# One transformer layer on eight cores: the last three query blocks and the output projection in plain fp32

## The chip, the cores and the metric

One Trainium2 chip, eight cores on two dies (cores 0 to 3 and 4 to 7), all running the same program on their own 64 of 512 rows. The time is device microseconds of the slowest core. Engines: TensorE (PE: matmuls; PEld: its weight loads), VectorE (DVE), ScalarE (ACT), GpSimd (POOL) and SyncE (SP), which issues nearly all loads. Each core has 16 DMA engines.

## The reference

One layer: RMS norm, one input projection, three kinds of attention, output projection with residual, RMS norm, a gated MLP with a causal depthwise convolution of width 3, residual.

```python
h = rms_norm(x, norm1_g[l])
proj = h @ w_in[l]
aq, ak, av, bq, bk, bv, cq, ck, cv, ciq, cik, ciw = jnp.split(proj, SPLIT_POINTS, axis=-1)
...
o = jnp.concatenate([oa.reshape(B, L, A_V), ob.reshape(B, L, B_Q), oc.reshape(B, L, C_Q)], axis=-1)
x = x + o @ w_out[l]
h = rms_norm(x, norm2_g[l])
g, u = jnp.split(h @ w_up[l], 2, axis=-1)
g = causal_dwconv(g, conv_w[l], conv_b[l])
x = x + (jax.nn.gelu(g, approximate=False) * u) @ w_down[l]
```

Width 2048, feed-forward width 5632, 16 heads of 128: heads 0 to 3 are group A (differential), 4 to 11 group B (window), 12 to 15 group C (top 128 keys).

## The kernel before

**Rows.** Each core computes its own 64 rows (`OWN`) and, for the convolution, the two rows ahead of them, the halo: `ROWS` = 66. Keys and values are computed for all rows that the core needs.

**Weights stream.** All weights come in tiles of 256 x 512 numbers (512 KB; 4 KB in each partition), 368 in all, in a fixed order: 72 of `w_in` (blocks ckv and iq interleaved, then ak, av, aq, bkv, cq, bq0, bq1, eight tiles each), 32 of `w_out` (tiles 72 to 103), 176 of `w_up` (from tile 104), 88 of `w_down`. Tiles are counted from 0 here. A tile goes into a slot of SBUF. `free` is the list of slots, unrolled when the program is built: 19 slots from the start, and more (`more_slots`) as places in SBUF are done with. A load waits on `pair_done`, the count of tiles that TensorE has finished, for the tile that used its slot last. SyncE issues the loads in order, so a load that waits holds up all behind it.

**Rounded matmuls.** For `w_in` and `w_out`, fp32 accuracy is made of three fp32r matmuls: a step `split` has ScalarE copy the weights rounded (`w_hi`, a ring of `HI_RING` = 5 tiles), VectorE takes the difference (`w_lo`, in the slot itself), four tiles ahead (`AHEAD`). The activations are split in the same way (`acts_hi`, `acts_lo`; for `w_out` `oT_hi`, `oT_lo`). `three` then does hi x hi, hi x lo, lo x hi (L1137 to L1139); a query block or a `w_out` tile is six of them with 66 columns of activations as weights of the array (`rows_pair`).

**Plain matmuls.** The MLP uses the loaded fp32 tile as it is. The gate half of `w_up` has 66 columns (L1216). The up half and `w_down` need own rows alone: `two_halves` (L1146 to L1153) puts the first 128 inputs in columns 0 to 63 and the second 128 in columns 64 to 127, and a matmul with `fold` adds the halves later. In the sum of squares at the start (L1268) four matmuls lie in four groups of 32 columns.

**Order.** `program_steps` writes one order for all engines: `("mm", i, part)` for each tile, and beside it the attention, at times given in tiles (`put(at, ...)`, the list `slots` for scores, softmax, transposes and values of each head). Every engine runs its own instructions of that list in order and waits on semaphores. Ends of use that free slots are constants in tiles (`A_END`, `C_END`, `SOFT_END` and so on). `w_out` goes group by group for groups A and C, then column by column; after each column `oevac` adds the residual, `xturn` transposes it for the MLP.

**In the MLP** each of 11 blocks (`SUPER`) has eight gate tiles, then eight up tiles; gate rows are scaled (`gevac`), transposed (`gturn`), convolved, passed through gelu, multiplied with the folded up rows (`uturn`, `gate`).

Of the kernel before, what the change touches and what calls it, by code (L numbers as in the profile page):

```python
# [18 lines left out]
F32 = mybir.dt.float32  # L19
F32R = mybir.dt.float32r  # L20
# [83 lines left out]
Q_BANK = {"iq": 7, "aq": 7, "cq": 7, "bq0": 0, "bq1": 3}  # L104
# [35 lines left out]
def program_steps():  # L140
# [24 lines left out]
    for name, norm, scale, turn in (("aq", 40.25, 41.75, 42.5), ("cq", 57.5, 60, 62.5), ("bq0", 64.75, 67.5, 71.5), ("bq1", 72.25, 75.5, 77.25)):  # L165
# [12 lines left out]
    for n, load, parts in ((0, B_HALF_END, (46, 47)), (1, B_HALF_END, (48, 49)), (2, 54.5, (58, 59)), (3, 60, (63, 64)),  # L178
                           (4, 67.5, (71,)), (5, 71.25, (75,))):
# [4 lines left out]
    slots = [50, 52.75, 55.5, 58.25, 60.5, 62, 63, 64.5, 66.25, 68, 69.75, 71.25, 72.5, 73.75, 75, 76.25, 77.5, 79, 80, 81, 82, 83,  # L184
             84, 85]
# [18 lines left out]
    put(UP_AT + 3.5, ("root2",))  # L204
    put(UP_AT + 6, ("dup",))
# [12 lines left out]
    def prepared(i):  # L218

        if i >= UP_AT:  # L220
            return []
# [10 lines left out]
    for i in range(TILES):  # L232
        if i + AHEAD < TILES:
            steps += prepared(i + AHEAD)
        for q in range(4):
# [4 lines left out]
            if q == 3:  # L240
# [14 lines left out]
def shared_uses(steps):  # L255
# [3 lines left out]
    one = {"ss", "rstd1q", "iw", "kturn", "ikturn", "qturn", "index", "turn", "values", "oturn", "xturn", "dup", "gturn", "uturn", "dfold"}  # L259
# [12 lines left out]
def trunk_kernel(nc, xT, xq, w_ckv, w_in, w_out, w_up, w_down, par_in, conv_in, lam_in, sinks_in, far_in, rel_bias, one_hot,  # L272
# [53 lines left out]
    late_at = place(2 * OT_RING * 4 * ROWS * 4)  # L326
    ident = tensor("ident", [P], F32, place(P * 4))
# [22 lines left out]
    rstd2g, rstd2_dup = column("rstd2g", 1), column("rstd2_dup", 1)  # L350
# [32 lines left out]
    for name, quarter_list in (("av", (0, 1, 4, 5)), ("bq1", (3, 7))):  # L383
# [10 lines left out]
    last_use |= {a: OUT_BEGIN for a in early_slots}  # L394
# [42 lines left out]
    oT_hi = tensor("oT_hi", [OT_RING, 4, ROWS], F32R, late_at)  # L437
    oT_lo = tensor("oT_lo", [OT_RING, 4, ROWS], F32R, late_at + OT_RING * 4 * ROWS * 4)
# [21 lines left out]
    split_slots = list(dict.fromkeys(slot_of[:UP_AT]))  # L460
# [13 lines left out]
    masks_loaded, resid_loaded = sem("masks_loaded"), sem("resid_loaded")  # L474
# [22 lines left out]
    o_evac, o_hi_ready, oT_ready = sem("o_evac"), sem("o_hi_ready"), sem("oT_ready")  # L497
# [6 lines left out]
    def emptied(step, part):  # L504
# [111 lines left out]
    def _(pool):  # L616
# [18 lines left out]
        for t, value in ((ident, 0.0), (fold, 0.0), (reverse, 0.0), (flip, 0.0), (ones, 1.0), (share, COL_GROUPS / P), (minus_half, -0.5), (mean_sq, 0.0)):  # L635
# [5 lines left out]
        for base in (0, -OWN, OWN):  # L641
            diagonal(fold[:], P, base, -1)
            settle()
        nc.gpsimd.memset(top8[:], 0.0).then_inc(consts, 1)

        def inverse_root(out_ap, sums, n, ready):

            rows, cols = sums.shape
            scratch = mean_sq[0:rows, 0:cols]
            linked(nc.gpsimd.tensor_scalar(scratch, sums, 1.0 / n, EPS, ALU.mult, ALU.add))  # L650
            settle()
            nc.gpsimd.tensor_tensor(out_ap, scratch, minus_half[0:rows, 0:cols], ALU.pow).then_inc(ready, 1)
# [5 lines left out]
        for step in steps:  # L658
# [59 lines left out]
            elif kind == "resid":  # L718

                pool.wait_ge(pair_done, SOFT_END)  # L720
                pool.dma_start(resid[0:ROWS, :], xq).then_inc(resid_loaded, 16)

                pool.dma_start(conv_par[:], conv_in).then_inc(conv_loaded, 16)
            elif kind == "root2":
                pool.wait_ge(ss2_summed, 1)
                inverse_root(rstd2[0:ROWS, :], ss2_sum[0:ROWS, :], D, rstd2_ready)

    @block.scalar
    def _(act):
# [5 lines left out]
        for step in steps:  # L735
# [27 lines left out]
            elif kind == "evac":  # L763
                b = step[1]
                name, _, tiles = W_IN_BLOCKS[b]
                last = LAST_OF[b] + 1
                if tiles is None:
# [8 lines left out]
                    else:  # L776
                        copy(natq[0:ROWS, :], acc, in_evac, rstd1q[0:ROWS, :])
# [21 lines left out]
            elif kind in ("knorm", "qnorm", "onorm"):  # L799
# [65 lines left out]
            elif kind == "oturn":  # L865
                f = GROUPS[step[1]][0]
                act.wait_ge(shared_full, shared_value)
                copy(oT_hi[:, step[1] % OT_RING], heads4(shared), o_hi_ready, par[:, PA_SUB:PA_SUB + 1] if f == 0 else 1.0)
            elif kind == "osquare":
# [4 lines left out]
                nc.scalar.activation(natq[0:ROWS, :], resid[0:ROWS, c * BLK:(c + 1) * BLK], ACT.Square,  # L874
# [594 lines left out]
```

## Time and profile before

| | us |
|---|---|
| median of 3 runs (683.63 to 684.83) | 684.61 |
| the profiled execution | 687.76 |
| its span on the slowest core (core 0) | 685.9 |
| spans of the eight cores | 678.4 to 685.9 |
| TensorE busy | 636.1 |
| VectorE busy | 232.7 |
| ScalarE busy | 221.4 |
| loads | 198.49 MB, mean 289 GB/s |

The profiled execution is 1.9 us longer than its span, and 3.15 us longer than the median of the runs. The granted clock of TensorE is 0.995 or more on every core. A busy TensorE says little, since the ends of matmuls are modelled; the spacing of their starts says more. An fp32 matmul stands in the rows as two records, its two parts, an fp32r matmul as one.

### The profile page before, as it was taken

Reading aid. Unit: us, or ns where it says so; the run is one execution under the profiler, and the core shown is the slowest. Engines: PE = TensorE matmul, PEld = TensorE weight load, DVE = VectorE, ACT = ScalarE, POOL = GpSimd, SP = SyncE. Lnnn points to the kernel's source line nnn. Section 1 sums busy time; section 2 is a strip of 40 time slices with the busy share of each in tenths; the row PEclk is TensorE's granted clock in tenths of the full one; section 3 lists DMA queues with packets and bytes.
Section 4 is the critical chain, followed back from the end, with each engine's and each line's share of the span. In section 5 each row is a group of like instructions: output and inputs, shape, how many; then the busy total and the mean of one; then the engine's idle time right before and its main releaser. Section 6 shows DMA issues by size and latency. Waiting matters only on the chain.

```text
span 685.9 us, 7058 instructions; the slowest of 8 cores (678.4 to 685.9 us)
## 1 busy us (share of the span) xinstructions
PE 636.1 (93%) x2660; PEld 319.5 (47%) x2660; DVE 232.7 (34%) x418; ACT 221.4 (32%) x381; POOL 58.2 (8%) x73
## 2 busy tenths in 40 slices
PE   5999999999997999999999999999999998676776
PEld 4778878886854666663333333333333332111111
DVE  3665347876478768770111001110111010000000
ACT  5866235237376778851111101110111010000000
POOL 2010000300364431000000000000000000000000
PEclk9999999999999999999999999999999999999999
DMA  7999522266996899999999999999999999999994
GB/s 229 300 311 340 199 93 92 77 223 215 321 315 189 258 294 333 317 346 331 323 345 332 325 344 321 337 340 320 336 337 329 333 330 327 337 335 321 347 312 161
DMA packets 60667, 198.49 MB, mean 289 GB/s; under 512 B 6950, under 2 KB 13878, under 8 KB 60568
## 3 DMA queue, kind: packets, MB, share of 16 engines
q1 hardware_dynamic: 60042, 196.47, 86.7%
q0 software_dynamic: 592, 1.58, 1.3%
q8 instruction: 21, 0.34, 0.2%
q14 instruction: 12, 0.10, 0.1%
HBM read 197.46 MB, written 0.57 MB: 289 GB/s over the span
## 4 chain that ended last, share of the span: by engine, by line
PE 70%; DMA 19%; DVE 5%; SPq 2%; ACT 2%; issue 1%; ACTq 0%; DVEq 0%
PE bank L1216 22%; DMA w_raw<-in_w_down 17%; PE bank L1152 13%; PE bank L1137 9%; PE bank L1138 9%; PE bank L1139 9%; DVE w_lo L942 3%; DMA x_raw<-in_xT 2%; SPq L586 2%; PE bank L1378 1%; ACT w_hi L731 1%; PE bank L1352 1%; PE bank L1239 1%; PE bank L1334 1%; DVE soft L1039 1%
## 5 line engine op out<-in xcount | busy, mean ns | idle before, releaser
L1216 PE MATMUL bank<-w_raw,x2T 128*66 128x512 f32 x352 | 155.4, 594 | 0.0
L942 DVE TENSOR_TENSOR w_lo<-w_raw,w_hi 128x1024 fp32r<-128x1024 f32 (+1 forms) x104 | 123.9, 1204 | 58.1 <-ACT w_hi L731 57.9
L731 ACT ACTIVATE w_hi<-w_raw 128x1024 fp32r<-128x1024 f32 (+1 forms) x104 | 106.2, 1031 | 52.7 <-PE bank L1139 49.2
L1152 PE MATMUL bank<-w_raw,gated 128*64 128x512 f32 x352 | 92.4, 621 | 31.0 <-DMA w_raw<-in_w_down 29.3
L1137 PE MATMUL bank<-w_hi,acts_hi 128*128 128x512 f32 (+2 forms) x304 | 119.6, 393 | 1.1 <-DVE w_lo L942 1.1
L1138 PE MATMUL bank<-w_lo,acts_hi 128*128 128x512 f32 (+2 forms) x304 | 115.8, 381 | 0.0
L1139 PE MATMUL bank<-w_hi,acts_lo 128*128 128x512 f32 (+2 forms) x304 | 115.4, 380 | 0.0
L1216 PEld LDWEIGHTS bank<-w_raw,x2T 128*66 128x66 f32 x352 | 47.3, 138 | 97.4 <-issue 97.2
L1152 PE MATMUL bank<-w_raw,x2T 128*64 128x512 f32 x352 | 80.4, 598 | 0.0
L1108 DVE SCALAR_TENSOR_TENSOR conv<-bank,conv_par,conv 128x64 f32<-128x64 f32 x88 | 18.9, 278 | 159.1 <-ACT conv L891 158.7
L1152 PEld LDWEIGHTS bank<-w_raw,gated 128*64 128x64 f32 x352 | 20.1, 137 | 102.0 <-DMA w_raw<-in_w_down 80.0
L1137 PEld LDWEIGHTS bank<-w_hi,acts_hi 128*128 128x128 f32 (+1 forms) x304 | 54.0, 178 | 21.7 <-issue 6.2
L1139 PEld LDWEIGHTS bank<-w_hi,acts_lo 128*128 128x128 f32 (+1 forms) x304 | 53.7, 177 | 14.9 <-issue 0.6
L1138 PEld LDWEIGHTS bank<-w_lo,acts_hi 128*128 128x128 f32 (+1 forms) x304 | 54.1, 178 | 13.1 <-issue 1.3
L731 ACT ACTIVATE g_nat<-bank,rstd2g 66x512 f32<-66x512 f32 x11 | 7.5, 685 | 153.7 <-PE bank L1216 153.7
L1152 PEld LDWEIGHTS bank<-w_raw,x2T 128*64 128x64 f32 x352 | 23.3, 136 | 47.4 <-issue 46.6
L1124 DVE TENSOR_TENSOR resid<-bank,resid 64x512 f32<-64x512 f32 (+1 forms) x5 | 2.9, 577 | 124.0 <-PE bank L1384 124.0
L731 ACT ACTIVATE d_nat<-bank 128x512 f32<-128x512 f32 (+1 forms) x5 | 2.5, 511 | 124.7 <-PE bank L1152 124.7
L1137 PE MATMUL bank<-w_hi,oT_hi 128*66 128x512 f32 x64 | 26.4, 413 | 0.0
L1138 PE MATMUL bank<-w_lo,oT_hi 128*66 128x512 f32 x64 | 25.2, 393 | 0.0
L1139 PE MATMUL bank<-w_hi,oT_lo 128*66 128x512 f32 x64 | 25.2, 393 | 0.0
L1120 DVE TENSOR_TENSOR gated<-bank,gelu_g 128x256 f32<-128x256 f32 x11 | 4.7, 425 | 53.2 <-PE bank L1378 53.2
(172 smaller groups left out, 434.4 us busy)
## 6 DMA issues: line engine op xcount, KB each, us to landing
w_raw<-in_w_up SPq DMA_DIRECT2D x176, 512.0 KB, 18.8
w_raw<-in_w_down SPq DMA_DIRECT2D x87, 512.0 KB, 19.3
w_raw<-in_w_in SPq DMA_DIRECT2D x64, 512.0 KB, 11.8
w_raw<-in_w_out SPq DMA_DIRECT2D x32, 512.0 KB, 8.1
x_raw<-in_xT SPq DMA_DIRECT2D x7, 512.0 KB, 11.4
w_raw<-in_w_ckv SPq DMA_DIRECT2D x8, 328.0 KB, 11.6
resid<-in_xq POOLq DMA_DIRECT2D x1, 528.0 KB, 9.7
x_raw<-in_xT SPq DMA_DIRECT2D x2, 256.0 KB, 5.7
```

What stands on the lines that cost most here:

```text
L586: sp.dma_start(w_raw[slot_of[i]][:, :, 0:width(i)], src).then_inc(raw_in[slot_of[i]], 16)
L731: ins = nc.scalar.activation(dst, src, ACT.Copy, scale=scale)
L942: v.tensor_tensor(w_lo[slot][:, :, 0:m], w_raw[slot][:, :, 0:m], wide(w_hi[:, i % HI_RING, :, 0:m]), ALU.subtract).then_inc(lo_ready, 1)
L1039: v.tensor_tensor_reduce(s, bank[b][0:ROWS, 0:keys], biases, 1.0, first, ALU.add, ALU.min, neg_max[0:ROWS, c]).then_inc(logits_ready, 1)
L1108: ins = v.scalar_tensor_tensor(conv[:, j, :], window, cp[:, tap:tap + 1], conv[:, j, :], ALU.mult, ALU.add)
L1137: nc.tensor.matmul(o, l_hi, r_hi, start=start, stop=False)
L1138: nc.tensor.matmul(o, l_hi, r_lo, start=False, stop=False)
L1139: return nc.tensor.matmul(o, l_lo, r_hi, start=False, stop=stop)
L1152: ins = nc.tensor.matmul(bank[b][OWN * k:OWN * (k + 1), :], lhs(k), w_raw[slot_of[i]][:, k, :], start=first, stop=last)
L1216: ins = nc.tensor.matmul(bank[b][0:ROWS, :], x2T[:, 2 * j + part, :], w_raw[slot_of[i]][:, part, :], start=j == 0 and part == 0, stop=j == ...
L1239: ins = nc.tensor.transpose(bank[b][:, j * ROWS:(j + 1) * ROWS], src[0:ROWS, j * P:(j + 1) * P], ident[0:ROWS, 0:ROWS])
L1334: nc.tensor.matmul(bank[b][0:ROWS, 0:keys.shape[-1]], qT[r, f, :], keys, start=True, stop=True).then_inc(shared_full, 1)
```

## The change

- The blocks cq, bq0 and bq1 (tiles 48 to 71) and all of `w_out` use the loaded fp32 weights as they are: no `split` for tiles from 48 (`KEYS_END`) on. Activations are plain too: `xq_own` (VectorE adds `acts_hi` and `acts_lo` of the 66 rows once) and `oT`, `oT_pad`.
- A tile is now `own_and_halo`: own rows in two column halves of one bank, then the halo rows in two of the four column groups of another bank; even tiles use groups 0 and 1, odd ones 2 and 3, and the halves are begun in alternating order. For `w_out` the halo of output column c is shifted by zeros (`oT_pad`), so that one bank takes all four columns as eight rows.
- VectorE adds the halves and groups: for a query block in `evac` (six operations, before: one copy on ScalarE), for `w_out` in `oevac` (two adds) and `ohalo` (four adds). The norm's scale moves from the copy into the square and into `qscale`.
- The halo goes through the second norm by itself: `x_halo` is loaded in four pieces by POOL, then `ohalo`, `hturn`, `hsum`, `root2h`, `flag`.
- In the MLP the eight up tiles come first, then the eight gate tiles; `uturn`, `gelu` and `gate` follow the gate tiles.
- Slots: four of the five tiles of the rounded ring become slots at tile 48, the fifth keeps `oT` and becomes one at `UP_AT`; quarters 3 and 7 of the activations become slots at tile 49, before in two steps with bq1. The slot that `late_at` gave ends at `XQ_BEGIN` = 45.
- Times in `put`, `slots` and the constants are set anew.

```diff
-Q_BANK = {"iq": 7, "aq": 7, "cq": 7, "bq0": 0, "bq1": 3}
+Q_BANK = {"iq": 7, "aq": 7}
+ROW_BLOCKS = {"cq": (0, 7), "bq0": (1, 2), "bq1": (7, 3)}
+OUT_BANKS, OUT_HALO = (0, 1, 2, 7), 3
...
-INDEX_END, A_END, OUT_BEGIN, C_END, C_SOFT_END, NAT_END, SOFT_END = 32, 64, 69, 71, 74, 78, 86
+INDEX_END, XQ_BEGIN, A_END, C_END, C_SOFT_END, NAT_END, SOFT_END = 32, 45, 62, 70, 73, 79, 86
...
     def prepared(i):
 
-        if i >= UP_AT:
+        if i >= KEYS_END:
             return []
...
-    for name, quarter_list in (("av", (0, 1, 4, 5)), ("bq1", (3, 7))):
+    for name, quarter_list in (("av", (0, 1, 4, 5)),):
...
-                         (UP_AT, slots(hi_at, hi_at + HI_RING * TILE))):
+                         (KEYS_END, slots(hi_at + TILE, hi_at + HI_RING * TILE)),
+                         (KEYS_END + 1, [a for q in (3, 7) for a in slots(acts_at + q * QUARTER, acts_at + (q + 1) * QUARTER)]),
+                         (UP_AT, slots(hi_at, hi_at + TILE))):
...
+            elif kind == "evac" and W_IN_BLOCKS[step[1]][0] in ROW_BLOCKS:
+                name = W_IN_BLOCKS[step[1]][0]
+                own, halo = (bank[b] for b in ROW_BLOCKS[name])
+                edge = natq[OWN:ROWS, :]
+                dve.wait_ge(q_turned, q_norms.index(step[1]))
+                dve.wait_ge(pair_done, LAST_OF[step[1]] + 1)
+                linked(v.tensor_copy(natq[0:OWN, :], own[0:OWN, :]))
+                linked(v.tensor_copy(edge, halo[0:HALO, :]))
+                settle()
+                linked(v.tensor_tensor(natq[0:OWN, :], own[OWN:, :], natq[0:OWN, :], ALU.add))
+                for g in range(1, COL_GROUPS):
+                    first = P // COL_GROUPS * g
+                    ins = v.tensor_tensor(edge, halo[first:first + HALO, :], edge, ALU.add)
+                    if g < COL_GROUPS - 1:
+                        linked(ins)
+                        settle()
+                ins.then_inc(rows_evac, 1)
...
+        def own_and_halo(i, banks, turn, first, opens_halo, last, closes_halo, own_of, halo_of):
+
+            own, halo = (bank[b] for b in banks)
+            loaded(i, 0)
+            odd = turn % 2
+            for k in (1, 0) if odd else (0, 1):
+                nc.tensor.matmul(own[OWN * k:OWN * (k + 1), :], own_of(k), w_raw[slot_of[i]][:, k, :], start=first, stop=last)
+            for k in range(2):
+                stationary = halo_of(k)
+                at = P // COL_GROUPS * (2 * odd + k)
+                ins = nc.tensor.matmul(halo[at:at + stationary.shape[-1], :], stationary, w_raw[slot_of[i]][:, k, :], start=opens_halo, stop=closes_halo)
+            ins.then_inc(pair_done, 1)
...
     for s in range(SUPER):
-        at = UP_AT + 2 * PAIRS * s + PAIRS
+        at = UP_AT + 2 * PAIRS * (s + 1)
         put(at + 1.25, ("gturn", s))
         put(at + 2, ("conv", s))
+        put(at + 3, ("uturn", s))
         put(at + 4, ("gelu", s))
-        put(at + PAIRS + 0.75, ("uturn", s))
-        put(at + PAIRS + 1, ("gate", s))
+        put(at + 4.5, ("gate", s))
```

TensorE, in block cq around the first scores of a group A head (`kT_a`). Before, each tile is six matmuls; here stand the second half of the second tile and the third tile, with the scores between its two halves:

```order
L1137 MATMUL bank<-w_hi,acts_hi 66x512
L1138 MATMUL bank<-w_lo_203,acts_hi 66x512
L1139 MATMUL bank<-w_hi,acts_lo 66x512
L1137 MATMUL bank<-w_hi,acts_hi 66x512
L1138 MATMUL bank<-w_lo_204,acts_hi 66x512
L1139 MATMUL bank<-w_hi,acts_lo 66x512
L1334 MATMUL bank<-kT_a,qT 66x512 x2
L1137 MATMUL bank<-w_hi,acts_hi 66x512
L1138 MATMUL bank<-w_lo_204,acts_hi 66x512
L1139 MATMUL bank<-w_hi,acts_lo 66x512
```

The second to fourth tile of cq in the changed program (`xq_own` are the plain activations; 64 columns are own rows, 2 the halo):

```order
L1250 MATMUL bank<-w_raw_158,xq_own 64x512 x2
L1254 MATMUL bank<-w_raw_158,xq_own 2x512 x2
L1250 MATMUL bank<-w_raw_159,xq_own 64x512 x2
L1254 MATMUL bank<-w_raw_159,xq_own 2x512 x2
L1454 MATMUL bank<-kT_a,qT 66x512 x2
L1250 MATMUL bank<-w_raw_160,xq_own 64x512 x2
L1254 MATMUL bank<-w_raw_160,xq_own 2x512 x2
```

Six matmuls of one width have become two pairs of two widths, and attention stands between whole tiles.

VectorE, in the same stage, between the scores of the first and second heads. Before, low parts of the weights stand among the attention's operations:

```order
L942 TENSOR_TENSOR w_lo_193<-w_raw_144,w_hi 128x1024 [waits hi_ready]
L942 TENSOR_TENSOR w_lo_206<-w_raw_157,w_hi 128x1024 [waits hi_ready]
L982 TENSOR_TENSOR nat<-nat,k_rstd 128x256 [waits k_rstd_ready]
L1048 RECIPROCAL inv_sum<-row_sum 66x2 [waits exp_ready]
L1051 TENSOR_SCALAR ratio<-inv_sum,row_sum,neg_lam 66x1 [waits dve_chain]
L1054 SCALAR_TENSOR_TENSOR soft_93<-soft_93,ratio 66x512 [waits dve_chain]
L1039 ISA soft_94,neg_max<-bank,bias_89 66x512 [waits shared_full,tables_ready]
```

In the changed program, a little later, at the end of block cq:

```order
L1005 COPY natq<-bank 64x512 [waits pair_done,q_turned]
L1006 COPY natq<-bank 2x512
L1008 TENSOR_TENSOR natq<-bank,natq 64x512 [waits dve_chain]
L1011 TENSOR_TENSOR natq<-bank,natq 2x512
L1011 TENSOR_TENSOR natq<-bank,natq 2x512 [waits dve_chain] x2
L1120 RECIPROCAL inv_sum<-row_sum 66x2 [waits exp_ready]
L1123 TENSOR_SCALAR ratio<-inv_sum,row_sum,neg_lam 66x1 [waits dve_chain]
L1126 SCALAR_TENSOR_TENSOR soft_95<-soft_95,ratio 66x512 [waits dve_chain]
```

The low parts are gone from VectorE's list, and the folding of the query block stands in it once per block.

## Rows read from the trace of the kernel before

**Rows 1.** The page: the span, and two lines of its forty slices.

```profile
span 685.9 us, 7058 instructions; the slowest of 8 cores (678.4 to 685.9 us)
...
DMA  7999522266996899999999999999999999999994
GB/s 229 300 311 340 199 93 92 77 223 215 321 315 189 258 294 333 317 346 331 323 345 332 325 344 321 337 340 320 336 337 329 333 330 327 337 335 321 347 312 161
```

**Rows 2.** Busy time by stretch: each engine's, then clock, DMA share, GB/s.

```profile
205.00:215.00 10.00, 7.32 (x30) 3.93 (x29) 9.45 (x18) 6.19 (x13) 0.81 (x1) 0.83 0.74 241
215.00:225.00 10.00, 9.19 (x54) 5.72 (x52) 8.43 (x15) 8.10 (x17) 8.43 (x8) 1.00 0.57 170
225.00:235.00 10.00, 9.82 (x56) 6.64 (x56) 6.61 (x9) 6.26 (x11) 3.40 (x5) 1.00 0.68 229
...
192.00:308.70 116.70, 111.15 (x578) 69.14 (x576) 92.57 (x146) 86.54 (x158) 34.03 (x35) 0.99 0.91 295
308.70:679.50 370.80, 339.79 (x1196) 105.77 (x1194) 27.13 (x107) 37.69 (x83) 0.76 (x2) 1.00 0.99 329
```

**Rows 3.** Waits of SyncE's queue, 192 to 308.7 us: total, times, longest.

```profile
SPq L586 <- PE bank L1139: 86.2, 49, 5.6
```

**Rows 4.** Timeline of TensorE in w_out: start, duration, instruction; twelve matmuls apart.

```profile
291.84 0.39 PE L1137 MATMUL bank<-w_hi,oT_hi 128*66 128x512 f32 x1
...
294.61 0.40 PE L1137 MATMUL bank<-w_hi,oT_hi 128*66 128x512 f32 x1
```

**Rows 5.** Timeline of TensorE: one head of group A, of C, of B.

```profile
215.15 0.41 PE L1239 MATMUL bank<-ident,soft 66*128 66x66 f32 x4
...
217.38 1.09 PE L1352 MATMUL bank<-v_a,pT 128*66 128x128 f32 x8 [0.81 <-ACT pT L731]
218.22 0.48 PE L1137 MATMUL bank<-w_hi,acts_hi 128*66 128x512 f32 x1
...
242.37 0.44 PE L1239 MATMUL bank<-ident,soft 66*128 66x66 f32 x4 [0.76 <-DVE inv_sum L1061]
242.65 1.02 PE L1334 MATMUL bank<-kT_c,qT 128*66 128x512 f32 x2
...
244.30 0.48 PE L1137 MATMUL bank<-w_hi,acts_hi 128*66 128x512 f32 x1
...
266.79 0.28 PE L1239 MATMUL bank<-ident,soft_b 66*128 66x66 f32 x2
...
267.70 0.48 PE L1137 MATMUL bank<-w_hi,oT_hi 128*66 128x512 f32 x1
```

**Rows 6.** Groups by line: count, busy us, mean ns, idle before; the stage, VectorE and ScalarE.

```profile
L942 DVE TENSOR_TENSOR w_lo<-w_raw,w_hi 128x1024 fp32r<-128x1024 f32 x52 | 63.4, 1237 | 18.7 <-ACT w_hi L731 18.7
L731 ACT ACTIVATE w_hi<-w_raw 128x1024 fp32r<-128x1024 f32 x52 | 54.3, 1054 | 7.6 <-PE bank L1139 7.0
...
L1080 DVE TENSOR_TENSOR resid<-bank,resid 66x512 f32<-66x512 f32 x4 | 2.7, 683 | 0.8 <-DMA resid<-in_xq 0.5 <-PE bank L1139 0.3
```

**Rows 7.** Timeline of TensorE: plain fp32 in quarters, in halves, with 66 columns.

```profile
17.70 1.06 PE L1268 MATMUL bank<-x_sq,share 128*32 128x512 f32 x8
18.69 0.42 PE L1137 MATMUL bank<-w_hi,acts_hi 128*128 128x328 f32 x1
...
323.05 1.94 PE L1152 MATMUL bank<-w_raw,x2T 128*64 128x512 f32 x8
324.92 0.47 PE L1239 MATMUL bank<-ident,g_nat 66*128 66x66 f32 x4
...
333.27 12.18 PE L1216 MATMUL bank<-w_raw,x2T 128*66 128x512 f32 x28
345.38 1.08 PE L1152 MATMUL bank<-w_raw,x2T 128*64 128x512 f32 x4
```

**Rows 8.** Loads issued from 85 to 132 us: count, size, median us to landing.

```profile
w_raw<-in_w_in SPq DMA_DIRECT2D x8, 512.0 KB, 3.4
```

More of the change, by code:

```diff
@@ L177, in program_steps @@
     put(31.5, ("hide",))
-    for n, load, parts in ((0, B_HALF_END, (46, 47)), (1, B_HALF_END, (48, 49)), (2, 54.5, (58, 59)), (3, 60, (63, 64)),
-                           (4, 67.5, (71,)), (5, 71.25, (75,))):
+    for n, load, parts in ((0, B_HALF_END, (46, 47)), (1, B_HALF_END, (48, 49)), (2, 52.5, (57, 58)), (3, 56.75, (62, 63)),
+                           (4, 66, (71,)), (5, 69.25, (75,))):
         put(load, ("bias_load", n))
@@ L633, in diagonal @@
                                            pattern=[[step, n]], channel_multiplier=1))
-        for t, value in ((ident, 0.0), (fold, 0.0), (reverse, 0.0), (flip, 0.0), (ones, 1.0), (share, COL_GROUPS / P), (minus_half, -0.5), (mean_sq, 0.0)):
+        for t, value in ((ident, 0.0), (fold, 0.0), (reverse, 0.0), (flip, 0.0), (ones, 1.0), (share, COL_GROUPS / P), (minus_half, -0.5), (mean_sq, 0.0), (pick, 0.0)):
             linked(nc.gpsimd.memset(t[:], value))
@@ L643, in _ @@
             settle()
+        for c in range(COLS):
+            diagonal(pick[:], HALO, -HALO * c, -1)
+            settle()
         nc.gpsimd.memset(top8[:], 0.0).then_inc(consts, 1)
@@ L1193, in mm @@
             elif i < UP_AT:
+                if part:
+                    return
                 f, c = OUT_TILES[i - OUT_AT]
-                if part == 0:
-                    pe.wait_ge(oT_ready, HEAD_ORDER.index(f) // 4 + 1)
                 m = HEAD_ORDER.index(f)
-                def product(k, hi, lo, start, stop):
-                    rows = (slice(None), m // 4 % OT_RING, m % 4 + k)
-                    return three(bank[c][0:ROWS, :], oT_hi[rows], oT_lo[rows], hi, lo, start, stop)
-                rows_pair(i, part, product, c, i - OUT_AT < COLS, f == GROUPS[3][2], (resid_ready, c + 1))
+                pe.wait_ge(oT_ready, m // 4 + 1)
+                first, turn = i - OUT_AT < COLS, m // 2
+                for b in ([OUT_BANKS[c]] if first else []) + ([OUT_HALO] if i == OUT_AT else []):
+                    fresh(b)
+                if first:
+                    acc_emptied[OUT_BANKS[c]] = (resid_ready, c + 1)
+                acc_emptied[OUT_HALO] = (halo_ready, 1)
+                own_and_halo(i, (OUT_BANKS[c], OUT_HALO), turn, first, c == 0 and turn < 2, f == GROUPS[3][2], c == COLS - 1 and turn >= 6,
+                             lambda k: oT[:, m // 4 % OT_RING, m % 4 + k, :],
+                             lambda k: oT_pad[:, m // 4 % OT_RING, m % 4 + k, PAD - HALO * c:PAD - HALO * c + COLS * HALO])
             elif i < DOWN_AT:
@@ L1206, in mm @@
                 half, j = divmod(n, PAIRS)
-                if s == 0 and half == 0 and part == 0:
-                    pe.wait_ge(x2_ready, j // 2 + 1)
-                if half == 0:
+                if s == 0 and part == 0:
+                    if half == 0:
+                        pe.wait_ge(x2_ready, j // 2 + 1)
+                    elif j == 0:
+                        pe.wait_ge(halo_x2_ready, 1)
+                if half == 1:
                     b = s % 2
@@ L1365, in _ @@
                 pe.wait_ge(resid_ready, c + 1)
-                transpose_rows(shared, resid[:, c * BLK:(c + 1) * BLK], 4).then_inc(shared_full, 1)
+                transpose_rows(shared, resid[:, c * BLK:(c + 1) * BLK], 4, OWN).then_inc(shared_full, 1)
+            elif kind == "hturn":
+                pe.wait_ge(halo_ready, 1)
+                transpose_rows(shared, x_halo, 4, COLS * HALO).then_inc(shared_full, 1)
+            elif kind == "hsum":
+                pe.wait_ge(halo_squared, 1)
+                nc.tensor.matmul(bank[shared][OWN:ROWS, 0:1], pick[0:COLS * HALO, :], halo_ss[0:COLS * HALO, :],
+                                 start=True, stop=True).then_inc(shared_full, 1)
             elif kind == "dup":
```

176 lines of the change are left out of this document (126 added, 50 removed).

## The prediction

> **What bounds the kernel now.** I read the page's slices first, then busy times by stretch, then single rows. The slices say the loads own the second half: from the sixteenth slice the DMA engines are at 9 tenths with 312 to 347 GB/s, the last slice apart [rows 1]. From 308.7 to 679.5 us they are 0.99 busy at 329 GB/s [rows 2]: 122.0 MB, 232.7 tiles of 524,288 bytes, so 1.59 us a tile. A tile's matmuls cost less on the mean (0.86 us where a tile's two matmuls lie in two column halves, 1.72 where both have 66 columns, below), so TensorE only follows. The end is therefore set by when the loads get going without a break and whether a full slot list stops them again.
>
> Where they stop now: between 205 and 235 us the DMA share is 0.74, 0.57 and 0.68 [rows 2], so 2.6 + 4.3 + 3.2 = 10.1 us of loading time are lost. SyncE sits waiting for a matmul to free a slot there (86.2 us in 49 waits between 192 and 308.7 us, [rows 3]). This is the stage that the change rewrites: tiles 48 to 103 (24 of w_in, 32 of w_out; counted from 0), which TensorE begins at 192.0 and ends at 308.7 us.
>
> **What those 116.7 us are.** A tile is six rounded matmuls; twelve of them start between 291.84 and 294.61 [rows 4], so 1.39 us a tile and 77.8 us for 56. The other 38.9 us are attention and waits. Attention from first to next tile's matmul: a head of group A 218.22 - 215.15 - 0.81 of idle = 2.26 us, of C 1.93, of B 0.91 [rows 5]. Four, four and eight heads make 24.0; the transposes of queries, keys, outputs and residual, at 0.28 us for four (242.37 to 242.65, [rows 5]), some 4.7 more: 28.7. So 10.2 us are waits, most of them for the rounding chain: VectorE spends 63.4 us on 52 low parts and ScalarE 54.3 us on the high ones [rows 6].
>
> **The change, term by term.**
> 1. *Rounding goes* for 56 tiles. It frees VectorE and ScalarE of the 63.4 and 54.3 us of [rows 6]. They are not the bound; what it gives is the 10.2 us of waits, of which I keep 2 (bounds 0 and 10.2).
> 2. *Slots come earlier.* Four slots of the rounded ring at the end of tile 47 and four quarters one tile later, instead of at the end of w_out and with the last query block. Eight tiles are 12.7 us of loading, just what covers the 10.1 us hole. If nothing got slower, the end would be 10.1 us earlier and no more: a share of 0.91 over the 116.7 us [rows 2] leaves no other idle loading time in the stage.
> 3. *Six rounded matmuls become two own-row matmuls (64 columns each, one per column half) and two halo matmuls (2 or 8 columns, in quarter groups).* This decides. Plain fp32 passes 512 columns in two parts: 28 parts take 333.27 to 345.38 us [rows 7], 0.86 us a matmul. Two halves run side by side: eight parts (two tiles) 323.05 to 324.92 = 1.87, which is 2 x 0.86 plus 0.15 [rows 7]. The four quarter groups run side by side too: eight parts 17.70 to 18.69 = 0.99 us [rows 7], 0.86 plus 0.13. So an own pair costs 0.86 and a halo pair, tiny as it is, again 0.86, and each group pays 0.13 to 0.15 when its neighbours have another width. No row shows halves next to quarters. Lower bound: the halo groups of an even tile lie in columns 0 to 63, and the next tile begins with its upper half; if they overlap freely, two tiles take three passes, 3 x 0.86 / 2 = 1.29 us a tile. Upper bound: nothing overlaps and both changes are paid, 1.01 + 0.99 = 2.00. I take 1.97, near the upper end, because all rows at a change of width show the same: the new width starts only when the old one is through, and a gap stands between them, whether it goes from 128 to 64, from 64 to 128 or to 32 and back. (A little under 2.00, since a halo has 2 or 8 columns of weights and the quarter group of the row has 32.) Against 1.39 this adds 56 x 0.58 = 32.5 us.
> The Trainium skill, TensorEngine Tiling (Array Packing), section Tiling Modes, Key Properties, says that changing the tiling mode, not just the tile, drains TensorE. By that sentence halves and quarters never overlap, and the sum is the one made here with 1.97. The trace agrees as far as it goes, with 0.15 us at each change, but shows none between halves and quarters.
> 4. *Attention now stands between narrow groups.* 29 places in the new order, each a change of width more: 29 x 0.15 = 4.4 us (bounds 0 and 4.4).
> 5. *Small work on VectorE*: each query block is folded by six operations, each w_out column by two in place of one, the halo by four more. At 0.68 us each (the residual add, [rows 6]) that is some 12 + 3 + 3 us, in place of 63.4; it lies beside TensorE. If a fold came late, the next block's query transposes would wait, at most 4 us a block.
> 6. *Up tiles first, halo chain* (four adds, four transposes, square, root): it has eight up tiles of 0.86 us, 6.9 us, as cover before the first gate tile. Without it TensorE would wait some microseconds while loads run on; the end does not see it. The later gate product of the last block has sixteen w_down tiles before its first reader. Four halo loads on POOL's queue carry 4 KB each. All of these: 0.
>
> **The sum.** TensorE ends w_out at 192.0 + 56 x 1.97 + 28.7 + 4.4 + 2 = 337.4 us, 28.7 later than now. Then the slots bite: unrolled from the free list, 45 w_up tiles fit in before the end of w_out, and tile 149 is the first that waits for it. A load issued into an empty queue lands after 3.4 us [rows 8]. After tile 149 there are 218 more: 337.4 + 3.4 + 218 x 1.59 = 687.4 us for the last landing, against 679.5 now, so +7.9. The hole at 205 to 235 us is filled, as meant, but the loads stop later and longer, behind a slower TensorE. The tail of 6.4 us after the last landing stays. The profiled execution took 687.76 us (span 685.9) and the median of the runs is 684.61, 3.15 lower; I add 7.9 to the median: **692.5 us**.
>
> **Rivals.**
> *Free overlap between halves and quarters (faster).* If only columns in common have to wait, a tile costs 1.29 us, TensorE ends w_out at 192.0 + 72.2 + 28.7 + 4.4 + 2 = 299.3, tile 149 is never late, and term 2 is the whole: -10.1, 674.5 us. For it: quarters among themselves and halves among themselves do overlap [rows 7], and the order of the halves is alternated so that they could. Against it: the gap at every change of width. It decides below 1.82 us a tile: from 679.5 back, 679.5 - 346.6 - 3.4 = 329.5 is the latest end of w_out that loses nothing, and (329.5 - 192 - 35.1) / 56 = 1.82. The Trainium skill, TensorE: Matmul & The Clock Gate, Part 3, describes matmuls of different column groups as running concurrently; read without the sentence on modes, it is this rival.
> *No overlap, but no gap between halves and quarters either.* 2 x 0.86 = 1.72 a tile, w_out ends at 323.4, last landing 673.4: -6.1, 678.5 us. The gaps in [rows 7] all have full width on one side, which leaves it open.
> *The waits stay* (the folds on VectorE in place of the low parts, behind the same scores): 10.2 instead of 2 on top of the forecast, w_out at 345.6, +16.1, 700.7 us. VectorE's load falls by some 45 us, so I hold it unlikely.
> *The change moves nothing*: the time would have to fall between two effects of opposite sign; only near 1.82 us a tile.
>
> **How the numbers follow.** Forecast (1.97, serial with gaps) 0.53, free overlap 0.30, serial without gaps 0.12, waits stay 0.05. The forecast's own spread comes from its bounds: no waits and no cost of 4 gives 331.0 and 686; 2.00 and 5 us of waits gives 342 and 697. The two faster cases hold 0.42, so the range reaches down to 674 and up to 699; below and above it some 0.15 are left. A measurement of this kernel tells 0.2% (1.4 us) from nothing. Faster 0.42, same 0.04 (the forecast's lower edge and the case near 1.82), slower 0.54.
>
> **What would show it.** In the new profile: start to start of consecutive own groups without attention between them (1.97, 1.72 or 1.29 us); the end of w_out's matmuls (337, 323 or 299 us); DMA share 0.98 or more from 205 to 235 us in all cases, and a new stretch below it somewhere between 235 and 340 us only if the forecast holds; SyncE's longest waits there. The prediction is wrong if consecutive tiles start less than 1.82 us apart, or if the loads show no hole before the end of w_out.

## The result and the profile after

| | before | after |
|---|---|---|
| median of the runs, us | 684.72 (683.63 to 684.95) | 703.75 (703.53 to 705.2) |
| profiled execution, us | 687.76 | 703.93 |
| its span on the slowest core | 685.9 (core 0) | 702.1 (core 2) |
| spans of the eight cores | 678.4 to 685.9 | 699.2 to 702.1 |

The change makes the kernel slower: 1.0286 times as long (95% interval 1.0268 to 1.0304), 19.0 us. The forecast was 692.5 with a range to 699, so the direction holds and the size does not. Rows of after are from core 2, its slowest. Tiles are numbered as in the prediction; when a tile is done, or its load lands, is read from the semaphore events of the same trace.

The page of after; its lines answer to [rows 1]:

```profile
span 702.1 us, 7194 instructions; the slowest of 8 cores (699.2 to 702.1 us)
...
DMA  8999522449999895679999999999999999999995
GB/s 226 302 306 348 175 78 90 147 154 284 327 300 329 267 269 159 202 205 341 309 330 341 324 337 336 324 340 331 329 341 322 341 334 325 341 324 335 344 319 172
```

The dip that stood in the thirteenth slice is gone. A longer one stands in the sixteenth to the eighteenth, 263 to 316 us. The same by stretch, against [rows 2] (engines, then clock, DMA share, GB/s):

```profile
205.00:215.00 10.00, 9.39 (x43) 2.34 (x43) 6.95 (x16) 2.90 (x9) 0.82 (x1) 1.00 1.00 294
215.00:225.00 10.00, 9.20 (x54) 3.59 (x54) 4.72 (x11) 3.83 (x10) 6.46 (x8) 1.00 0.99 341
225.00:235.00 10.00, 10.00 (x51) 2.96 (x50) 0.80 (x2) 1.52 (x4) 5.09 (x6) 1.00 0.79 264
...
250.00:265.00 15.00, 11.02 (x69) 5.13 (x69) 5.65 (x10) 3.57 (x10) 3.24 (x4) 0.90 0.79 238
265.00:280.00 15.00, 15.00 (x65) 4.05 (x62) 4.64 (x12) 4.20 (x15) 3.59 (x5) 0.88 0.54 163
280.00:300.00 20.00, 19.56 (x103) 7.03 (x101) 4.41 (x23) 7.43 (x27) 0.00 (x0) 1.00 0.64 197
300.00:316.00 16.00, 16.00 (x78) 3.74 (x78) 0.00 (x0) 1.74 (x7) 3.27 (x6) 1.00 0.78 214
316.00:344.00 28.00, 28.00 (x122) 5.08 (x120) 5.10 (x9) 2.17 (x6) 0.00 (x0) 1.00 1.00 337
```

The hole of 205 to 235 us lost 10.1 us of loading before and 2.2 us now. From 250 to 316 us, 3.2 + 6.9 + 7.2 + 3.5 = 20.8 us are lost that were not. From 316 us on the loads run at full pace again, although w_out's matmuls go on to 343.3 us.

TensorE, start and duration, two tiles of a query block without attention between them:

```profile
193.02 1.08 PE L1250 MATMUL bank<-w_raw,xq_own 128*64 128x512 f32 x4
194.03 1.03 PE L1254 MATMUL bank<-w_raw,xq_own 128*2 128x512 f32 x4
194.99 1.08 PE L1250 MATMUL bank<-w_raw,xq_own 128*64 128x512 f32 x4
196.00 1.03 PE L1254 MATMUL bank<-w_raw,xq_own 128*2 128x512 f32 x4
```

Own pair to halo pair is 1.01 us, halo pair to the next own pair 0.96: 1.97 us a tile, as forecast. The longest stop of TensorE is further on, before the first tile of w_out:

```profile
258.25 1.11 PE L1418 MATMUL bank<-flip,natq 66*128 66x66 f32 x8
...
259.45 1.04 PE L1472 MATMUL bank<-v_c,pT 128*66 128x128 f32 x8
264.46 1.97 PE L1250 MATMUL bank<-w_raw,oT 128*64 128x512 f32 x4 [3.98 <-DVE natq L1011]
266.37 1.88 PE L1254 MATMUL bank<-w_raw,oT_pad 128*8 128x512 f32 x4
```

It stands still for 3.98 us, and the tile behind the stop takes 1.97 + 1.88 where others take 1.08 + 1.03: that is the lower of the clock's two levels, and the stretches above have 0.90 and 0.88. What it waited for is VectorE's fold of the last query block (start, duration, VectorE):

```profile
259.91 0.68 DVE L1005 COPY natq<-bank 64x512 f32<-64x512 f32 x1 [5.23 <-ACT qT L765]
...
262.07 2.14 DVE L1011 TENSOR_TENSOR natq<-bank,natq 2x512 f32<-2x512 f32 x3
```

The fold of bq1 writes `natq`, which bq0's query transposes (L1418, at 258.25) read until 259.4; ScalarE's copy of them (`qT`) comes next, so the fold begins at 259.91 and ends at 264.2. The first w_out tile needs it, because w_out's halo rows accumulate in bank 3, `OUT_HALO`, and bank 3 is where bq1's halo rows lie.

Waits from 190 to 345 us, TensorE's and (192 to 343.3 us) SyncE's queue: total, times, longest.

```profile
PE bank L1250 <- DVE natq L1011: 4.0, 1, 4.0
PE bank L1411 <- DVE neg_max L1111: 0.8, 1, 0.8
PE bank L1472 <- ACT pT L765: 0.6, 1, 0.6
PE bank L1454 <- ACT qT L765: 0.4, 1, 0.4
...
SPq L606 <- PE bank L1254: 119.2, 53, 9.6
```

TensorE waits 5.8 us in all, 4.0 of them here. SyncE's 119.2 us stand beside the 86.2 of [rows 3]. How the loads fare is in the issue groups, count, size and median us from issue to landing, of three stretches, 265 to 306, 306 to 330 and 330 to 345 us:

```profile
w_raw<-in_w_up SPq DMA_DIRECT2D x15, 512.0 KB, 4.5
...
w_raw<-in_w_up SPq DMA_DIRECT2D x16, 512.0 KB, 12.8
...
w_raw<-in_w_up SPq DMA_DIRECT2D x8, 512.0 KB, 6.8
```

4.5 us is a load that finds the queue nearly empty (3.4 in [rows 8]), 12.8 one with many ahead of it. So until 306 us a load goes out only when TensorE gives back a slot, and that is every 2.8 us (tiles 73 to 86 in 36.7 us, with the heads of two query blocks between them), against 1.59 us for a load. Tile 85, the 86th (`SOFT_END` = 86), is the last of the attention stage; its end, at 306.6 us, frees a batch of slots and fills the queue. Tile 128 is the first load that waited for it: it went out at 306.6 us and landed at 315.3 us (299.6 before), tile 149 at 349.6 (333.4 before), both 16 us late, and the rest took as long as before.

### The profile page after: what moved, and what is told of

Read it like the earlier page. It is cut to its first block, busy times and chain, and to the rows that moved or that the text cites. A ratio compares the mean times of both kernels' runs of the same rounds, so it can differ in the third digit from the quotient of the medians.

```text
span 702.1 us, 7194 instructions; the slowest of 8 cores (699.2 to 702.1 us)
## 1 busy us (share of the span) xinstructions
PE 668.3 (95%) x2778; PEld 291.9 (42%) x2778; DVE 185.6 (26%) x387; ACT 167.2 (24%) x328; POOL 53.9 (8%) x85
## 4 chain that ended last, share of the span: by engine, by line
PE 86%; DMA 9%; DVE 2%; ACT 1%; issue 0%; SPq 0%; DVEq 0%; ACTq 0%
PE bank L1336 22%; PE bank L1241 17%; DMA w_raw<-in_w_down 8%; PE bank L1250 8%; PE bank L1254 8%; PE bank L1226 8%; PE bank L1227 7%; PE bank L1228 7%; PE bank L1505 2%; PE bank L1359 2%; PE bank L1454 2%; PE bank L1472 1%; DMA x_raw<-in_xT 1%; PE bank L1388 1%; PE bank L1418 1%; PE bank L1411 0%
## 5 line engine op out<-in xcount | busy, mean ns | idle before, releaser
L1336 PE MATMUL bank<-w_raw,x2T 128*66 128x512 f32 x352 | 153.4, 594 | 0.0
L1241 PE MATMUL bank<-w_raw,gated 128*64 128x512 f32 x352 | 85.3, 613 | 14.7 <-DMA w_raw<-in_w_down 14.5
L1226 PE MATMUL bank<-w_hi,acts_hi 128*128 128x512 f32 (+2 forms) x256 | 98.2, 384 | 0.9 <-DVE w_lo L993 0.9
L1227 PE MATMUL bank<-w_lo,acts_hi 128*128 128x512 f32 (+2 forms) x256 | 96.1, 375 | 0.0
L1228 PE MATMUL bank<-w_hi,acts_lo 128*128 128x512 f32 (+2 forms) x256 | 95.6, 373 | 0.0
L1336 PEld LDWEIGHTS bank<-w_raw,x2T 128*66 128x66 f32 x352 | 47.7, 138 | 104.2 <-issue 104.2
L993 DVE TENSOR_TENSOR w_lo<-w_raw,w_hi 128x1024 fp32r<-128x1024 f32 (+1 forms) x48 | 55.6, 1165 | 31.5 <-ACT w_hi L765 31.3
L765 ACT ACTIVATE w_hi<-w_raw 128x1024 fp32r<-128x1024 f32 (+1 forms) x48 | 47.5, 1003 | 35.9 <-PE bank L1228 34.8
L1250 PE MATMUL bank<-w_raw,oT 128*64 128x512 f32 x128 | 35.4, 632 | 4.0 <-DVE natq L1011 4.0
L1254 PE MATMUL bank<-w_raw,oT_pad 128*8 128x512 f32 x128 | 33.9, 608 | 0.0
L1250 PE MATMUL bank<-w_raw,xq_own 128*64 128x512 f32 x96 | 25.9, 618 | 0.0
L1254 PE MATMUL bank<-w_raw,xq_own 128*2 128x512 f32 x96 | 24.7, 592 | 0.0
## 6 DMA issues: line engine op xcount, KB each, us to landing
resid<-in_xq POOLq DMA_DIRECT2D x1, 512.0 KB, 10.2
```

Source lines behind the costliest of these rows:

```text
L765: ins = nc.scalar.activation(dst, src, ACT.Copy, scale=scale)
L993: v.tensor_tensor(w_lo[slot][:, :, 0:m], w_raw[slot][:, :, 0:m], wide(w_hi[:, i % HI_RING, :, 0:m]), ALU.subtract).then_inc(lo_ready, 1)
L1226: nc.tensor.matmul(o, l_hi, r_hi, start=start, stop=False)
L1227: nc.tensor.matmul(o, l_hi, r_lo, start=False, stop=False)
L1228: return nc.tensor.matmul(o, l_lo, r_hi, start=False, stop=stop)
L1241: ins = nc.tensor.matmul(bank[b][OWN * k:OWN * (k + 1), :], lhs(k), w_raw[slot_of[i]][:, k, :], start=first, stop=last)
```

## Experiments

Each was timed beside the kernel before on its own chip, where that took 688.1 us (first four), 687.7 (next four) and 685.0 (last two). Times are therefore told as the difference to it; the changed kernel itself stands at +19.0. Rows are of core 2.

**1. Other accumulators for w_out.**

```diff
-OUT_BANKS, OUT_HALO = (0, 1, 2, 7), 3
+OUT_BANKS, OUT_HALO = (0, 2, 7, 3), 1
```

> The changed kernel with other accumulators for w_out: halo rows in bank 1, own rows in banks 0, 2, 7 and 3, where it was bank 3 and 0, 1, 2, 7. In the changed kernel TensorE stands still for 4.0 us before the first w_out tile (260.2 to 264.3 us) and runs that tile 1.7 us longer at a lower clock. Theory 'bank': the stop is there because w_out's halo rows use bank 3, which the halo rows of bq1 have until VectorE has folded them. Then the stop and the slow tile go, w_out ends near 343.3 - 5.7 = 337.6 us and the time is near 698 us. Rival 'late anyway': the stop belongs to the attention of bq1, which needs the same fold, and moves to its scores; w_out ends within 2 us of 343.3 and the time stays within 2 us of 703.8.

Measured: 700.28 us, +12.2 (ratio 1.0182, 1.0164 to 1.0200). The stop is gone, and the granted clock is 1.00 from 250 to 280 us:

```profile
260.15 1.04 PE L1472 MATMUL bank<-v_c,pT 128*66 128x128 f32 x8
261.12 1.08 PE L1250 MATMUL bank<-w_raw,oT 128*64 128x512 f32 x4
262.12 1.03 PE L1254 MATMUL bank<-w_raw,oT_pad 128*8 128x512 f32 x4
```

From tile 71 to tile 73 it takes 7.6 us in place of 13.6: 4.0 of waiting and 2.0 of the lower clock. w_out ends at 337.9 us, near the 337.4 of the forecast. The bank was the cause of the stop, and the stop costs about 7 us of the 19. The time is still 4.3 us above the +7.9 of the forecast, so the end of w_out is not the whole of the miss.

**2. Halo matmuls of two tiles together.**

```diff
-            for k in range(2):
-                stationary = halo_of(k)
...
+            later.append((i, [halo_of(k) for k in range(2)], opens_halo, closes_halo))
+            if odd:
+                for i, lhs, opens, closes in later:
+                    for k in range(2):
+                        at = P // COL_GROUPS * (2 * (i % 2) + k)
+                        ins = nc.tensor.matmul(halo[at:at + lhs[k].shape[-1], :], lhs[k], w_raw[slot_of[i]][:, k, :], start=opens, stop=closes)
+                    ins.then_inc(pair_done, 1)
+                later.clear()
...
```

> The changed kernel with the halo matmuls of two tiles put together: the own matmuls of two tiles, then four halo matmuls at once, one in each column group (an even tile's slot is given back with the odd tile's). Theory 'serial groups with a gap at each change of width': two tiles cost 3 x 0.86 + 0.25 = 2.83 us in place of 2 x 1.97 = 3.94, 28 x 1.11 = 31 us less; w_out ends between 312 us and 322 (if the folds and the softmax chain are waited for more), tile 149 is not late (it is not before 329.5) and the time is 674 to 682 us, below both kernels. Rival 'free order': if the two halo matmuls of a tile already shared time with the next tile's own ones, nothing is saved and the time stays near 704. Rival 'VectorE sets the stage': w_out ends at most 10 us earlier, 693 to 700 us.

Measured: 691.0 us, +2.9 (1.0044, 1.0028 to 1.0060): 16 us better than the changed kernel and still behind the kernel before. The step of two tiles came as worked out, 2.85 us where one group is whole:

```profile
301.95 1.94 PE L1252 MATMUL bank<-w_raw,oT 128*64 128x512 f32 x8
303.82 1.04 PE L1258 MATMUL bank<-w_raw,oT_pad 128*8 128x512 f32 x8
304.80 0.46 PE L1364 MATMUL bank<-ident,resid 64*128 64x64 f32 x4
```

w_out ends at 317.1 us, inside what was expected, yet the time is 9 us above it (5.6 as a difference to the kernel before, which took longer on this chip). The loads show why; clock and share stand in the third and second column from the end:

```profile
250.00:265.00 15.00, 11.35 (x50) 4.03 (x51) 5.46 (x14) 2.93 (x11) 0.86 (x2) 0.77 0.69 229
265.00:280.00 15.00, 14.55 (x88) 5.93 (x91) 5.86 (x20) 6.70 (x25) 2.74 (x4) 1.00 0.90 262
280.00:300.00 20.00, 20.00 (x124) 5.96 (x118) 0.97 (x6) 3.71 (x14) 3.29 (x6) 1.00 0.90 242
```

The 4.0 us stop and the low clock behind it are still there, and the loads run dry during it, long before w_out ends. My expectation asked only whether tile 149 would be late; what counts is every slot that the attention stage gives back late.

**3. Column halves always in the same order.**

```diff
-            for k in (1, 0) if odd else (0, 1):
+            for k in (0, 1):
```

> The changed kernel with the two column halves of an own pair always in the same order, where odd tiles began with the upper half. Theory 'serial': nothing overlaps between column halves and quarter groups, so a tile stays at 1.97 us and the time within 1.5 us of the changed kernel's 703.8. Rival 'overlap by columns': the alternation lets a tile start beside the halo matmuls of the one before; without it a tile takes up to 0.25 us more, 56 tiles 14 us, and the time goes to 706 to 718 us.

Measured once: 706.19 us, +18.1. Tiles still start 1.97 us apart:

```profile
193.47 1.08 PE L1250 MATMUL bank<-w_raw,xq_own 128*64 128x512 f32 x4
...
195.44 1.08 PE L1250 MATMUL bank<-w_raw,xq_own 128*64 128x512 f32 x4
```

The alternation, which was meant to let halves and quarters share time, does nothing. The time alone could be read the other way, as 706.19 lies in the rival's range from 706; but the kernel before took 688.1 on this chip, and the difference to it is 0.9 us below the changed kernel's. That part of the rival "free overlap" is settled.

**4. Halo matmuls left out in 48 of 56 tiles.**

```diff
-            for k in range(2):
+            for k in range(2 if opens_halo else 0):
...
```

> The changed kernel without the halo matmuls of 48 of its 56 tiles in plain fp32 (the first two tiles of each query block and of w_out keep them), so the halo rows lack most of their sums. Theory 'serial groups with a gap': such a tile costs 0.86 us in place of 1.97, 48 x 1.11 = 53 us less TensorE time; w_out ends at 290 us, or up to 310 where the softmax and fold chains are waited for; the loads then run without a break from 205 us on and the time is 673 to 679 us, where the earlier slots alone would bring it. Rival 'the stage is set by waits': w_out ends after 325 us and the time is over 685 us.

Measured once: 677.82 us, -10.2. The prediction's term 2 said that filling the hole gives 10.1 us and no more. The loads now have no hole:

```profile
205.00:215.00 10.00, 7.45 (x40) 2.61 (x37) 7.83 (x18) 4.40 (x12) 1.37 (x2) 1.00 0.98 287
...
265.00:280.00 15.00, 15.00 (x88) 6.73 (x87) 3.52 (x18) 7.72 (x31) 1.30 (x3) 1.00 1.00 333
```

The 4.0 us stop was in this run too. It cost nothing, since the queue held loads enough.

**5. Both edits, 2 and 1.**

> The changed kernel with both edits of before: the halo matmuls of two tiles put together, and w_out's halo rows in bank 1. With the first alone TensorE waited 4.0 us for the fold of bq1 and then ran at a lower clock, and the loads had a hole at 250 to 300 us (shares 0.69 and 0.90); tile 86 was done at 290.5 us, w_out at 317.1. Theory 'loads wait for the tiles of the attention stage': without that stop tile 86 is done near 284.5 us, tile 128 lands at 291 to 294 in place of 297.0, and 239 more loads of 1.59 us and 6.4 us behind them give a span of 677 to 681 us; the time is 678 to 683 us, below the kernel before by 0.3 to 1.3%. Rival 'the softmax chain takes it back' (VectorE and ScalarE set the stage, the wait moves to the scores of bq1): tile 86 is done after 288 us and the ratio to the kernel before stays at 1.003 to 1.006.

Measured: 683.84 us, -3.9 (0.9939, 0.9921 to 0.9957). This version is faster than both kernels. Its ratio lies where the theory had it, and the time 0.8 us above the theory's 683. The expectation's times for "tile 86" are those at which the load behind the 86th tile (85 from 0), tile 128, goes out: 290.5 us in experiment 2, near 284.5 expected. Here it goes out at 285.4 and lands at 292.6, inside the 291 to 294 of the theory, and the rival's line at 288 is not reached. Part of the hole is left, so the 10.2 us of experiment 4 are not reached:

```profile
265.00:280.00 15.00, 14.55 (x94) 6.10 (x90) 3.52 (x18) 7.07 (x26) 0.00 (x0) 1.00 0.75 262
280.00:300.00 20.00, 20.00 (x124) 5.28 (x118) 1.38 (x2) 2.46 (x9) 3.29 (x6) 1.00 0.83 255
```

**6. Slots given back as before the change.**

```diff
-    for name, quarter_list in (("av", (0, 1, 4, 5)),):
+    for name, quarter_list in (("av", (0, 1, 4, 5)), ("bq1", (3, 7))):
...
-                         (KEYS_END, slots(hi_at + TILE, hi_at + HI_RING * TILE)),
-                         (KEYS_END + 1, [a for q in (3, 7) for a in slots(acts_at + q * QUARTER, acts_at + (q + 1) * QUARTER)]),
-                         (UP_AT, slots(hi_at, hi_at + TILE))):
+                         (UP_AT, slots(hi_at, hi_at + HI_RING * TILE))):
```

> The changed kernel with its slots given back as in the kernel before: the ring of rounded tiles at the end of w_out, the four quarters with the tiles of bq1. Unrolled, 124 and no longer 128 is then the first tile whose slot waits for tile 86, the last of the attention stage, and 145 in place of 149 the first that waits for w_out's end. Theory 'loads wait for the attention stage': four tiles fewer ahead cost 4 x 1.59 = 6.4 us, the time is near 710 us, and the hole at 205 to 235 us is back (shares below 0.8). Rival 'the stop of the loads behind w_out costs the same whatever lies ahead': the time stays within 2 us of 703.8.

Measured once: 712.0 us, +24.3, 5.2 above the changed kernel where 6.4 was expected. The hole is back, and deeper than before the change:

```profile
205.00:215.00 10.00, 9.44 (x44) 2.33 (x42) 6.99 (x15) 3.10 (x9) 0.82 (x1) 1.00 0.75 200
215.00:225.00 10.00, 9.15 (x52) 3.54 (x53) 4.68 (x12) 3.63 (x10) 6.26 (x8) 1.00 0.48 137
```

Tile 124 is now the first load that waits for tile 85. Four loads fewer ahead of the attention stage cost nearly their loading time.

**7. Halo stationary of the query tiles widened to 64 columns.**

```diff
...
-                at = P // COL_GROUPS * (2 * odd + k)
+                at = OWN * k if stationary.shape[-1] == OWN else P // COL_GROUPS * (2 * odd + k)
...
-                                     lambda k: xq_own[:, 2 * j + k, 0:OWN], lambda k: xq_own[:, 2 * j + k, OWN:])
+                                     lambda k: xq_own[:, 2 * j + k, 0:OWN], lambda k: xq_own[:].rearrange("p k r -> p (k r)")[:, (2 * j + k) * ROWS + OWN:(2 * j + k) * ROWS + 2 * OWN])
```

> The changed kernel with the halo matmuls of the 24 query tiles widened from 2 to 64 columns (the 62 more are other rows' values in rows of the halo bank that nobody reads) and put in the two column halves, so own and halo matmuls have one width. w_out is unchanged. Theory 'a gap at each change of width': an undisturbed query tile goes from 1.97 to 1.72 us, 24 x 0.25 = 6 us less, the bq1 tiles end near 252 us and the time is 695 to 700 us. Rival 'a gap wherever own and halo groups meet' (bank or start of a new accumulation, not the width): a tile stays at 1.97 us and the time within 2 us of 703.8.

Measured once: 700.33 us, +12.6, so 6.4 less than the changed kernel. Own (L1245) and halo (L1249) now follow at 0.86 us each, 1.72 a tile:

```profile
193.39 1.03 PE L1245 MATMUL bank<-w_raw,xq_own 128*64 128x512 f32 x4
194.25 1.03 PE L1249 MATMUL bank<-w_raw,xq_own 128*64 128x512 f32 x4
195.11 1.03 PE L1245 MATMUL bank<-w_raw,xq_own 128*64 128x512 f32 x4
```

Here 62 columns that nobody reads are cheaper than a change of width. The Trainium skill, TensorEngine Tiling (Array Packing), section Tiling Modes, Key Properties, says that a change of the tiling mode drains TensorE; experiments 3 and 7 agree with it, 1.97 us with either order and 1.72 with one width. The fold is two operations shorter here, and the wait for it fell from 4.0 to 2.5 us, so the 6.4 us are not the width alone. From tile 47 to tile 71 it takes 63.3 us in place of 67.2: 3.9 less where 6 were expected, so bq1's tiles end at 255.1 us and not near 252. What took the rest back is not shown.

**8. As 4, with the slots as in 6.**

> The changed kernel without the halo matmuls of 48 of its 56 tiles in plain fp32, as an experiment before, and with its slots given back as in the kernel before. Without the halo matmuls and with the new slots it took 10.2 us less than the kernel before and its loads had no hole. Theory 'the new slots fill the hole at 205 to 235 us and that is all': the hole is back with shares of 0.6 to 0.8, and the time lies within 3 us of the kernel before. Rival 'less work on TensorE fills it': no hole, and the time stays some 10 us below the kernel before.

Measured once: 686.65 us, -1.1. The hole is back with 0.71 from 205 to 225 us:

```profile
215.00:225.00 10.00, 10.00 (x62) 4.90 (x59) 2.64 (x4) 3.30 (x8) 8.70 (x11) 1.00 0.71 223
```

With 4 this separates the two halves of the change: without the cost of the halo matmuls, the earlier slots are worth some 9 us, by filling that hole.

**9 and 10. Attention moved out of the pairs of tiles, and 5 once more.**

```diff
+    for i in range(KEYS_END + 2, UP_AT, 2):
+        beside[4 * i - 1] = sum(beside[4 * i - 1:4 * i + 4], [])
+        beside[4 * i:4 * i + 4] = [[], [], [], []]
```

> The version with halo matmuls of two tiles together and w_out's halo rows in bank 1, and with the attention's steps that stand between an even and an odd tile moved ahead of the even one, so that none parts the own matmuls of a pair of tiles: 21 interruptions in place of 30, 77 changes of width in place of 102 by the order of the program. Theory 'a gap of 0.13 us at each change': 25 x 0.13 = 3.3 us less for TensorE, tile 86 done 2 to 3 us earlier than at 288.4, and the time 1 to 3 us below the same version without the move, a ratio to the kernel before of 0.990 to 0.993. Rival 'the softmax chain': attention asked for up to a tile earlier waits for VectorE and ScalarE in place of the gaps; tile 86 is done no earlier and the time is within 1 us of the same version, or above it.

> The version with halo matmuls of two tiles together and w_out's halo rows in bank 1 once more, beside the one with moved attention: a ratio to the kernel before of 0.992 to 0.996, as measured.

Measured: 682.25 us with the move (0.9965, 0.9951 to 0.9979), 681.79 without (0.9950, 0.9936 to 0.9964). The gain of version 5 is repeated; the move brings nothing. TensorE's waits from 190 to 345 us are 5.3 us in place of 3.0, the largest of them for the softmax:

```profile
PE bank L1420 <- DVE neg_max L1115: 2.8, 1, 2.8
```

From tile 47 to tile 86 (counted from 0, as in the 288.4 of the expectation) it takes 97.3 us, and 95.3 without the move. Behind that wait the granted clock is lower too: 0.89 from 205 to 235 us, 1.00 without the move. So the softmax chain and the clock behind it took back what fewer changes may have saved, as the rival had it; the saving itself can't be read apart.

## Why the prediction was too low

The miss is 11.2 us, and its parts can be read off. *w_out ended at 343.3 us and not 337.4*: 5.9. *Tile 149 landed 6.3 us after that and not 3.4*: 2.9. *The base*: before, the profiled execution was 3.15 us above the median, and I carried that over; after, it is 0.2 above, so 3.0. No run shows why the profiled execution of before lay above its median; the same kernel took 685.0 to 688.1 us on the chips of the experiments. The last stretch, from tile 149's landing to the end, was 352.5 us against 353.0, which takes 0.5 off.

- **Term 1's waits (rounding goes, 2 of 10.2 us stay) are the step that failed.** 5.8 us of waits and 2.0 us of low clock stood in the stage, 7.8 in place of 2. Of these, 4.0 of waiting and the clock belong to one fold, which term 5 priced at up to 4 us and the sum put at nothing; experiment 1 shows it, with another bank w_out ends at 337.9. The reason was wrong as well. The 10.2 us were what a subtraction left, and the prediction put most of them down to the rounding chain. TensorE's waits in that stage of the kernel before (core 0, 192 to 308.7 us: total, times, longest) are 5.4 us, all for steps of the softmax and none for a rounded weight or a low part:

```profile
PE bank L1291 <- DVE neg_max L1039: 2.7, 1, 2.7
PE bank L1239 <- DVE inv_sum L1061: 1.7, 3, 0.8
PE bank L1352 <- ACT pT L731: 0.8, 1, 0.8
PE bank L1239 <- DVE soft L1054: 0.2, 1, 0.2
```

After the change the attention's waits are 1.8 us, so that the 2 of the sum is near them is luck. Whether the low parts in VectorE's list had made the softmax late is not shown, and the other 4.8 of the 10.2 us are not placed. The rival "the waits stay" had 10.2 for all of this and a chance of 0.05. The argument against it was VectorE's load, and that fell indeed, from 92.6 to 45.1 us busy in the stage; but this wait was made by one late operation, not by a busy engine.

- **Term 2 (earlier slots fill the 10.1 us hole)** holds but for 2.2 us: shares of 1.00, 0.99 and 0.79 where they were 0.74, 0.57 and 0.68, and some 9 us between experiments 4 and 8.
- **Term 3 (1.97 us a tile)** holds to the digit, and its reason too: no overlap between halves and quarters (experiment 3), a gap at each change of width (experiment 7).
- **Term 4 (29 more changes of width, 4.4 us)** fits the sum, but was not measured apart: the 152.2 us from tile 48 to w_out's end are 110.3 + 28.7 + 4.4 + 7.8 and 1.0 that is not placed, and the 28.7 is itself an estimate.
- **Term 5 (folds beside TensorE)** had the right price, 4.2 us a block, and the wrong victim. It named the next block's transposes. The fold of the last block was waited for by the first w_out tile, through a bank that both use; the bank numbers stand in the diff, and I had not followed in time who reads each of them last.
- **Term 6** holds: the gate tiles' matmuls (L1336) have 0.0 us of idle time before them on the page.
- **The sum** let the loads stop once, at tile 149 and w_out's end. They were stopped from 250 us on, by each slot of the attention stage, and got going for good with tile 128, behind tile 85. From there 21 loads take 34.3 us, so tile 149 would have landed near 349 even with an earlier end of w_out. In experiment 1 w_out ended 5.4 us earlier and tile 149 landed 5.8 us earlier, but tile 85 had moved by 5.3, so that run can't tell the two conditions apart. They fall within about a microsecond of each other; that the sum came as near as it did owes something to that luck. Experiment 2 tells them apart: w_out ended at 317.1 us, 12 us before the 329.5 that the prediction took for the latest end without a loss, and the loads had lost time all the same.

Neither of the prediction's two signs of being wrong appeared: tiles start 1.97 us apart, and the hole stands before w_out's end. The rivals with free overlap and without gaps fall with experiments 3 and 7 and the 1.97 us. What remains open is the rest of the hole at 265 to 300 us in version 5, about 6 us against experiment 4; experiment 9 tried to shorten the stage and did not.

## What to carry to other kernels

When loads are the bound and slots come back from a slower engine, compare for each stretch how often a slot comes back with how long a load takes; here the end followed the last stretch in which the queue ran empty, not the stage's end. Work of few columns between wide work cost here a whole pass and two gaps, 1.11 us a tile; gather it, or widen it to its neighbour's shape. For each bank that a new stage takes over, look up who reads it last and when: one late fold behind a shared accumulator cost 4.0 us of waiting and 2.0 us of clock.

## What the runs showed of the hardware

- A pair of halo matmuls with 2 of 32 columns in quarter groups beside halves takes 0.96 us with its gap, a pair with 64 columns in halves 0.86 (experiment 7): the narrower stationary made TensorE slower. Four in the four quarter groups took hardly more, 304.80 - 303.82 = 0.98 us (experiment 2).
- After an idle stretch of 4.0 us four matmul records took 1.97 us in place of 1.08. Without that stretch (experiment 1) they took 1.08. In experiment 7, with 2.5 us of waiting at the same place, the granted clock from 250 to 265 us was 0.89.
